# The last two blocks of the modulation row move from the projections to the transition before the expert loop

### What does this kernel compute?

```python
mod_x = (silu_c @ w_mod[l] + b_mod[l])[:, None, :]
mod_c = (silu_c_ctx @ w_mod[l] + b_mod[l])[None, None, :]
sh1, sc1, g1, sh2, sc2, g2 = jnp.split(mod_x, 6, axis=-1)
...
hx = rms_norm(x, attn_pre_norm[l]) * (1 + sc1) + sh1
hc = rms_norm(ctx, attn_pre_norm[l]) * (1 + csc1) + csh1
ox, oc = token_mixing(hx, hc, w_in[l], ...)
x = x + g1 * rms_norm(ox, attn_post_norm[l])
hx = rms_norm(x, ffn_pre_norm[l]) * (1 + sc2) + sh2
fx = hierarchical_moe(hx, w_group[l], b_group[l], w_router[l], b_router[l],
                      w_gate[l], w_up[l], w_down[l])
x = x + g2 * rms_norm(fx, ffn_post_norm[l])
```

### What does the change do?

The chunks of blocks 10 and 11 no longer stand around the last projection turn. Their 2 MB pieces of w_mod are loaded after attention, into memory that later holds expert weights; the SiLU column that they need is copied aside at the start (`late_silu`). Chunk 10 stands ahead of the last tile's transposes in the transition, its spread behind that tile's logits, chunk 11 after the first step of routing, its spread behind the position matmuls. VectorE multiplies the two halves of g2 after the routing. The row goes through bank 4, the spreads through banks 5 and 6. The loads of expert slots 0, 3 and 5, issued before after attention, are issued later, each behind a wait on the late blocks.

```diff
--- before.py
+++ after.py
@@ -127,9 +127,10 @@
     rope_tmp = [at(f"rope_tmp{g}", [P, 10, HD], F32, (76 + 4 * g) * KB) for g in range(2)]
     KS = at("KS", [P, KVH, 2, 2 * HD], F32R, 84 * KB)
     gains = at("gains", [P, 10, HD], F32, 88 * KB)
-    modrow = at("modrow", [P, CHUNK], F32, 88 * KB + 2560 + 2048)
-    spad = at("spad", [P, KD, 32], F32, 88 * KB + 2560 + 4096)
-    ctx_tmp = at("ctx_tmp", [P, 2, HD], F32, 88 * KB + 2560 + 4096 + 1024)
+    spad = at("spad", [P, KD, 32], F32, 88 * KB + 2560)
+    ctx_tmp = at("ctx_tmp", [P, 2, HD], F32, 88 * KB + 2560 + 1024)
+    modrow = at("modrow", [P, CHUNK], F32, 94 * KB)
+    late_slot = [at(f"late_slot{j}", [P, KD, CHUNK], F32, o * KB) for j, o in enumerate((0, 48))]
     PT = [at(f"PT{j}", [P, 2, NKB, SEQ], F32, o * KB) for j, o in enumerate((70, 0))]
     mix_tmp = at("mix_tmp", [P, D], F32, 64 * KB)
     junk = at("junk", [P, D], F32, 72 * KB)
@@ -217,6 +218,7 @@
     modcol = keep("modcol", [P, 4, 2, KD], F32)
     NS = 6 + 8 + 4 + 4 + 4
     ss = keep("ss", [P, NS], F32)
+    late_silu = keep("late_silu", [P, KD], F32)
     ms = keep("ms", [P, NS], F32)
     rstd = keep("rstd", [P, NS], F32)
     bss = keep("bss", [P, 10], F32)
@@ -290,7 +292,9 @@
         TURN = [0, 1, NT, 2, 3, NT + 1]
         LAST_TURN = len(TURN) - 1
         MODS = {1: 4, 4: 8}
-        SHADOW = {2: 6, 5: 10}
+        SHADOW = {2: 6}
+        LATE = (NMOD - 2, NMOD - 1)
+        LATE_BANK = {LATE[0]: 5, LATE[1]: 6}
         BANKS = [3 if ti < NT else 2 for ti in TURN]
         ROPED = [sum(2 if ti < NT else 1 for ti in TURN[:t]) for t in range(len(TURN))]
         STK = {}
@@ -390,8 +394,14 @@
             load_mod(3)
             load_w_in(range(KD // 2, KD))
             sp.dma_start(xin[:, NT:, :], ctx_tok[0].rearrange("(t p) d -> p t d", p=P)).then_inc(ctx_in, 16)
-            for i in range(4, NMOD):
+            for i in range(4, LATE[0]):
                 load_mod(i)
+
+            def load_late(n):
+
+                sp.dma_start(late_slot[n][:, :, :],
+                             w_mod[0][:, LATE[n] * CHUNK:(LATE[n] + 1) * CHUNK].rearrange("(k p) n -> p k n", p=P)
+                             ).then_inc(wmod_in[mod_slot(LATE[n])], 16)
 
             def load_half(i, pair):
 
@@ -416,16 +426,22 @@
             sp.dma_start(wout[:, :, :], w_out[0].rearrange("(k p) n -> p k n", p=P)).then_inc(w_out_in, 16)
             sp.wait_ge(sc_done, len(UNITS))
             sp.dma_start(x1[:, :, :], x[0].rearrange("(t p) d -> p t d", p=P)).then_inc(x_again, 16)
+            load_late(1)
             sp.wait_ge(av_done, 8)
-            for j in (0, 3, 5):
-                load_slot(j, 0)
+            load_late(0)
             sp.wait_ge(proj_done[1], NT)
             load_slot(2, 0)
+            sp.wait_ge(mod_done, LATE[0] + 1)
+            load_slot(0, 0)
             sp.wait_ge(x1_ready, NT)
             load_slot(1, 0)
+            sp.wait_ge(mod_done, LATE[1] + 1)
+            load_slot(3, 0)
             sp.wait_ge(parts_ready, NT)
             sp.wait_ge(ffn_sq, NT)
             load_slot(4, 0)
+            sp.wait_ge(modx_done, LATE[1] + 1)
+            load_slot(5, 0)
             with sp.Fori(1, PAIRS) as p:
                 for i in range(12):
                     sp.wait_ge(slot_used[i], p)
@@ -483,6 +499,31 @@
                         last = mm(PS[:, 7, 2 * b:2 * b + 2], modrow[:, b * P:(b + 1) * P], sel(i, 2),
                                   start=True, stop=True)
                 last.then_inc(modx_done, 1)
+
+            def late_chunk(n):
+
+                i = LATE[n]
+                pe.wait_ge(wmod_in[mod_slot(i)], 16 * ((i - 4) // 2 + 2))
+                if n:
+                    pe.wait_ge(modrow_ready, i)
+                else:
+                    pe.wait_ge(spad_ready, 3)
+                    pe.wait_ge(ta_ready, NT)
+                for kk in range(2):
+                    for g in range(4):
+                        k = 2 * g + kk
+                        last = mm(PS[32 * g:32 * g + 32, 4, :], late_silu[:, k:k + 1].to_broadcast([P, 32]),
+                                  late_slot[n][:, k, :], start=(kk == 0), stop=(kk == 1))
+                last.then_inc(mod_done, 1)
+
+            def late_spread(n):
+
+                i = LATE[n]
+                pe.wait_ge(modrow_ready, i + 1)
+                if n:
+                    pe.wait_ge(sum_ready, NT)
+                mm(PS[:, LATE_BANK[i], :], sel(i, 1).to_broadcast([P, P]), modrow[:, :], start=True, stop=True
+                   ).then_inc(modx_done, 1)
 
             def x_transposes(ks):
 
@@ -612,6 +653,7 @@
 
                 pe.wait_ge(small_in, SMALL)
                 pe.wait_ge(pn_ready, sum(BANKS))
+                pe.wait_ge(modx_taken, LATE[0])
                 for k in range(KD):
                     last = mm(PS[:, 3, 0:NG + NE], modcol[:, 2, 0, k:k + 1].to_broadcast([P, P]), wr[:, k, :],
                               start=(k == 0), stop=(k == KD - 1))
@@ -632,7 +674,7 @@
             head_transposes(LAST_TURN)
             pe.wait_ge(stk_evac[0], stk_count(len(STK), 0))
             pe.wait_ge(stk_evac[1], stk_count(len(STK), 1))
-            pe.wait_ge(modx_taken, NMOD)
+            pe.wait_ge(modx_taken, LATE[0])
 
             pe.wait_ge(bf_ready, 1)
 
@@ -790,9 +832,12 @@
                     logits(ti - 2)
                 out_project(ti, 1)
             logits(NT - 2)
+            late_chunk(0)
             h2_transposes(NT - 1)
             logits(NT - 1)
-
+            late_spread(0)
+            pe.wait_ge(gdiff, 1)
+            late_chunk(1)
 
             pe.wait_ge(mask_ready, 1)
             for ti in range(NT):
@@ -802,7 +847,7 @@
             for tj in range(NT):
                 last = mm(PS[:, 3, NT * NE:(NT + 1) * NE], onesb[:, :], maskb[:, tj, :], start=(tj == 0), stop=(tj == NT - 1))
             last.then_inc(pos_done, 1)
-
+            late_spread(1)
 
             SCAT_BANKS = (5, 6, 7, 0, 1, 5, 6, 7)
 
@@ -928,6 +973,7 @@
             gather(0, 1)
             pe.wait_ge(route_ready, 1)
             fullest = pe.value_load(cmax[0:1, 0:1], min_val=0, max_val=SEQ)
+            pe.wait_ge(modx_taken, NMOD)
             pairs_of(0)
             sums(0)
             with pe.If(fullest > CAP):
@@ -963,7 +1009,7 @@
                 act.wait_ge(mod_done, mod_turn(i) + 1)
                 if mod_turn(i):
                     act.wait_ge(modx_done, mod_turn(i))
-                fn(modrow[0:98, :], PS[0:98, 6, :], ACT.Copy).then_inc(modrow_ready, 1)
+                fn(modrow[0:98, :], PS[0:98, 4 if i in LATE else 6, :], ACT.Copy).then_inc(modrow_ready, 1)
 
             for ti in range(NT):
                 if ti:
@@ -972,6 +1018,8 @@
                 fn(junk_in[:, :], xin[:, ti, :], ACT.Square, accum_out=ss[:, S_IN + ti:S_IN + ti + 1]).then_inc(in_sq, 1)
             act.wait_ge(in_rstd, 2)
             fn(xin[:, 3, :], xin[:, 3, :], ACT.Copy, scale=rstd[:, S_IN + 3:S_IN + 4]).then_inc(xn_ready, 1)
+            act.wait_ge(spad_ready, 1)
+            fn(late_silu[:, :], spad[:, :, 0], ACT.Copy).then_inc(spad_ready, 1)
             for k in range(1, KD, 2):
                 act.wait_ge(xt_done, k + 1)
                 fn(hT[:, k, 0:SEQ], PS[:, k % 6, :], ACT.Copy).then_inc(xta_out, 1)
@@ -1134,6 +1182,8 @@
                 fn(junk[:, :], x1[:, ti, :], ACT.Square,
                    accum_out=ss[:, S_FFN + ti:S_FFN + ti + 1]).then_inc(ffn_sq, 1)
                 act.wait_ge(ffn_rstd, ti + 1)
+                if ti == NT - 1:
+                    mod_row(LATE[0])
                 fn(xhigh[:, ti, :], x1[:, ti, :], ACT.Copy, scale=rstd[:, S_FFN + ti:S_FFN + ti + 1]).then_inc(high_cut, 1)
                 if ti + 1 < NT:
                     mix_a(ti + 1)
@@ -1141,6 +1191,7 @@
 
             act.wait_ge(gdiff, 1)
             fn(gexp[:, :, :], g1t[:, :, :], ACT.Exp).then_inc(gexp_ready, 1)
+            mod_row(LATE[1])
             act.wait_ge(d21_ready, 1)
             fn(e21[:, :], mt_[:, :], ACT.Exp).then_inc(e21_ready, 1)
 
@@ -1224,7 +1275,7 @@
                 if part in (2, 5):
                     g = (g1p if part == 2 else g2p)[:, half * CHUNK:(half + 1) * CHUNK]
                     dve.wait_ge(rowgain_in, 32)
-                    tt(g, PS[:, 7, :], g, ALU.mult).then_inc(modx_taken, 1)
+                    tt(g, PS[:, LATE_BANK[i] if i in LATE else 7, :], g, ALU.mult).then_inc(modx_taken, 1)
                     return
                 which = {0: 0, 1: 1, 3: 2, 4: 3}[part]
                 for who in range(2):
@@ -1599,6 +1650,8 @@
             dve.wait_ge(route_ready, 1)
             fullest = dve.value_load(cmax[0:1, 0:1], min_val=0, max_val=SEQ)
             dve.wait_ge(zeroed, 4)
+            mod_take(LATE[0])
+            mod_take(LATE[1])
             one_round(0)
             cp(bss[:, 1:2], bss[:, 1:2]).then_inc(last_split, 1)
             with dve.If(fullest > CAP):
```

### What did one profiled run look like?

One profiled execution on the slowest core, in us unless ns is written; L12 is line 12 of the kernel. 1 busy time (PEld: TensorE's weight loads), 2 busy tenths in 40 slices (PEclk: granted clock), 3 DMA queues, 4 the chain that ended last, 5 costly groups with the idle time before them and its releaser, 6 DMA issues.

```text
span 925.7 us, 11604 instructions
## 1 busy us (share of the span) xinstructions
PE 868.7 (94%) x4131; PEld 441.6 (48%) x4131; DVE 413.0 (45%) x758; ACT 257.0 (28%) x536; POOL 41.6 (4%) x70
## 2 busy tenths in 40 slices
PE   3999999799999999959999999999999999999996
PEld 2445645555666545544445444444444445434532
DVE  2117443767777713353434343433343334333435
ACT  3034222576566523211210121012111111111102
POOL 2101011000000001030000000000000000000002
PEclk9999999999999999959999999999999999999998
DMA  9985413400000170077999999999999999999993
GB/s 326 384 324 193 172 41 142 181 2 1 1 1 1 69 296 1 2 270 261 381 394 389 397 397 391 393 397 397 388 396 397 394 390 397 397 390 394 397 395 120
DMA packets 104584, 246.67 MB, mean 266 GB/s; under 512 B 5844, under 2 KB 6044, under 8 KB 104552
## 3 DMA queue, kind: packets, MB, share of 16 engines
q1 hardware_dynamic: 103712, 244.36, 70.3%
q0 software_dynamic: 528, 1.28, 0.5%
q10 hardware_dynamic: 312, 0.60, 0.2%
HBM read 244.13 MB, written 2.10 MB: 266 GB/s over the span
## 4 chain that ended last, share of the span: by engine, by line
PE 90%; DVE 4%; ACT 3%; issue 2%; DMA 1%; SPq 0%; POOL 0%; DVEq 0%; ACTq 0%
PE PS L847 24%; PE PS L905 12%; PE PS L598 6%; PE PS L739 6%; PE PS L513 5%; PE PS L691 4%; PE PS L835 4%; PE PS L816 3%; PE PS L817 3%; PE PS L836 3%; PE PS L675 3%; PE PS L463 2%; PE PS L826 2%; PE PS L656 2%; ACT Pb L1089 2%
## 5 line engine op out<-in xcount | busy, mean ns | idle before, releaser
L847 PE MATMUL PS<-slot,xT 128*64 128x512 f32 x1024 | 226.2, 594 | 1.1 <-DVE xT L1537 1.1
L847 PEld LDWEIGHTS PS<-slot,xT 128*64 128x64 f32 x1024 | 71.8, 137 | 143.5 <-issue 143.5
L1553 DVE TENSOR_TENSOR acc<-PS,acc 128x512 f32<-128x512 f32 x128 | 80.5, 680 | 99.7 <-PE PS L836 99.7
L905 PE MATMUL PS<-slot,hidT 128*64 128x512 f32 x512 | 116.7, 598 | 0.8 <-DVE hidT L1576 0.8
L905 PEld LDWEIGHTS PS<-slot,hidT 128*64 128x64 f32 x512 | 34.1, 136 | 64.3 <-issue 63.3
L1150 ACT ACTIVATE xg<-PS 128x512 f32<-128x512 f32 x16 | 9.6, 600 | 197.0 <-PE PS L817 197.0
L598 PE MATMUL PS<-win,hT 128*128 128x512 f32 (+1 forms) x160 | 57.7, 511 | 0.0
L1089 ACT ACTIVATE Pb<-PS,nm 128x768 f32<-128x768 f32 (+2 forms) x64 | 52.4, 819 | 19.2 <-DVE nm L1389 18.6
L835 PE MATMUL PS<-yH,MT 128*128 128x512 f32 x136 | 57.5, 423 | 0.0
L739 PE MATMUL PS<-wout,oT 128*128 128x512 f32 x128 | 56.5, 594 | 0.8 <-ACT oT L1067 0.8
L1359 DVE COPY PT<-PS 128x512 f32<-128x512 f32 (+2 forms) x64 | 37.8, 591 | 39.3 <-PE PS L677 38.8
(11 more groups left out here) (222 smaller groups left out, 1028.9 us busy)
## 6 DMA issues: line engine op xcount, KB each, us to landing
slot<-in_w_gate SPq DMA_DIRECT2D x128, 512.0 KB, 11.3
slot<-in_w_up SPq DMA_DIRECT2D x128, 512.0 KB, 11.4
slot<-in_w_down SPq DMA_DIRECT2D x64, 1024.0 KB, 13.3
mslot<-in_w_mod SPq DMA_DIRECT2D x12, 2048.0 KB, 10.3
win<-in_w_in SPq DMA_DIRECT2D x8, 768.0 KB, 15.6
wout<-in_w_out SPq DMA_DIRECT2D x1, 4096.0 KB, 12.9
xin<-in_x SPq DMA_DIRECT2D x2, 1024.0 KB, 6.7
x<-in_x SPq DMA_DIRECT2D x1, 2048.0 KB, 7.7
```

The lines of the kernel that those rows point to most:

```text
L847: last = mm(PS[CAP * e:CAP * (e + 1), 3 + m, :], xT[:, k, CAP * e:CAP * (e + 1)], slot[j][:, e, k % 4, :], start=(k == 0), stop=(k == KD - 1))
L905: last = mm(PS[CAP * e:CAP * (e + 1), 6 + n, :], hidT[:, f, CAP * e:CAP * (e + 1)], down_slot(4 + f // 2)[:, e, f % 2, n * 512:(n + 1) * 512],
L1553: tt(a, PS[:, (5, 6, 7, 0, 1, 5, 6, 7)[s], :], a, ALU.add).then_inc(acc_added, 1)
```

### How long did it take before?

| | before |
|---|---|
| median of 3 runs | 926.53 us (925.37 to 926.88) |
| profiled execution | 927.49 us |
| its span | 925.7 us |
| PE busy | 868.7 us (94%) |
| DVE busy / ACT busy | 413.0 us (45%) / 257.0 us (28%) |
| PE share of the chain that ended last | 90% |
| mean DMA rate over the span | 266 GB/s |

### What was predicted before the run?

The prediction took PE to set the time at both ends of the change. From 926.5 us it added 1.1 for the projections and took off 2.4 for the transition: 925.2 us, range 921.5 to 929.0.

### Faster or slower?

About level: a run takes 0.19% more time than it did.

The change made the kernel slightly slower: 928.54 us median of 11 runs (926.66 to 929.54) against 926.2 us before (925.29 to 928.38), a ratio of 1.0019 with a 95% interval of 1.001 to 1.0027 (the two medians alone give 1.0025). The profiled execution took 928.22 us, its span is 926.3 us. Of them, one of the kernel before (1154.46 us) and one with slot 5 early (1148.95 us) ran at a mean granted clock of 0.75 and are left out of the ratios.

The account below looks back on a forecast made before the run.

Parts of the forecast that it names:

- The step that failed: Expert weights: loads issued later still arrive before use, and the expert loop is unchanged; no time was put on it.
- the removal is hidden: End of projections: 7.17 us of projection ends near 162.2, then PE idles about 4.5 us, waiting for VectorE's split of KS.
- the cost of the gap: Between projections and head transposes: the 4.5 us gap halves the clock; this end costs about 1 us net.
- the half clock: Behind the new gap: the 12 transposes of 1.53 us and their followers run at half clock, 2 us lost.
- a removed spread and row copy: Behind 166.67 us: ScalarE's 0.60 us row copy and a spread leave the path, 0.9 us gained.
- The transition: Ahead of the last transposes: the late chunk fills the 2.69 us gap; if it keeps the clock, routing starts 2.4 us earlier.
- the gathers to stay as cold as before: First gathers after routing: probably as cold as now, a granted clock of 0.60 over 411 to 417 us.
- The way to slower that the prediction named: Half clock lasts into first attention units, costing 4 to 5 us, and transition clock isn't kept: 930 us; slower overall 0.20.

### Why was the prediction wrong?

The prediction was 925.2 us, with 921.5 to 929.0 as its range, and faster or the same as the likely outcomes; the measured 928.54 us lies in the range, but on the other side of the 926.2 us before, and the change is a small loss and not a small gain.

**The step that failed** was the sentence that weights loaded later still arrive before their use and that the expert loop is unchanged. It holds for the first twelve pairs, in which PE waited for no slot. But the loads form one stream of 16 pairs. The stream needs 31.9 us per pair (12.58 MB at 394 GB/s), PE 30.67 us, so a delay at the head of the stream isn't absorbed: it comes back at the tail once the head start is used up. The change delayed the end of the first pair's loads from before 416 us to about 425.8 us (an estimate from 11.88 MB moved by 424 us), 6.4 us behind the first reload request, since slots 0, 3 and 5 could no longer be filled right after attention. PE's distance from pair to pair rose from 30.67 to 31.75, 31.94 and 31.94 us in the last three, a loss of 3.6 us, with waits for DMA ahead of its matmuls that the kernel before doesn't have. This is the main cause of the measured outcome. With the first load of slot 5 put back to its early place (and that of slot 4 put last in exchange), and the rest of the change kept, PE's matmuls waited for no slot, the last pairs kept 30.67 us, and the kernel took 925.48 us in place of 928.54. With nothing of the modulation moved and only the first loads made late, the kernel before took 934.11 us against 926.87 in the same session, with 6.1 us lost in five of its last pairs.

**The projections: right that the removal is hidden, the cost of the gap too high.** The prediction said that PE would idle about 4.5 us; it idled 4.46. It said that the clock would fall, and the mean granted clock was 0.66 over 165 to 170 us (part of it at 1.2 and part at 2.4 GHz), where it had been 1.00. The 16 transposes behind the gap took 3.54 us; before, the first 12 took 1.53 and the next four 0.65. I had put the net cost at about 1.1 us. Attention started at 174.72 us, before at 174.78, and since the kernel after was already 0.27 us ahead at 153 us, the cost is 0.2 us. The clock was back at full by 170 us, and the end of this stretch hangs on VectorE's last split of KS, which started at 171.75 us and before at 171.64; PE waited 0.50 us for it. So neither the 2 us put down for the half clock nor the 0.9 us put down for a removed spread and row copy showed at its full size.

**The transition: right, and the size about right.** The late chunk ahead of the last transposes kept the clock at 1.00 from 392 to 408 us, and the 16 logit matmuls took 1.98 us instead of 3.63. The prediction had the routing 2.4 us earlier; it came 2.2 us earlier (the gathers started at 408.94 against 411.16 us), and the loop 3.1 us earlier. The further 0.9 us is luck of this profile: the prediction took the gathers to stay as cold as before, but the clock came back after 6 of the 16 gathers instead of 10, while with the same work ahead of them and slot 5 loaded early it came back after 14. With filler matmuls in this gap, and nothing else changed, the kernel before took 925.23 us, against 926.87 in the same session (ratio 0.9985, interval 0.9972 to 0.9999): the gain needs only the kept clock, and not the moved modulation.

**The way to slower that the prediction named** didn't happen: it was a cold clock lasting into attention, with 930 us. The real one was in the stretch that it took to be unchanged.

What stays open is part of the size. The two profiled spans differ by 0.6 us and the medians by 2.3 us. A sooner return of the clock in the transition can help only a kernel whose end PE sets, which may widen the difference on the median; that wasn't tried. The executions on record fit it in part. In the second session of the kernel before, the seven with a mean granted clock of 0.988 took 925.6 to 926.3 us and those with 0.982 to 0.986 took 926.5 to 928.4 us; its profile, at 0.985, is one of the latter. The 11 executions of the kernel after, at 0.988 to 0.993, show no such order (929.32 us at 0.988, 926.66 at 0.991, 928.66 at 0.993). But the four executions with all first loads late do show it (932.95 us at 0.987, 935.55 at 0.982), though PE waits for slots there, so the cause stays open.

### What carries over to other kernels?

Where a loop streams weights at nearly the rate of the compute, compare the two per pass over all passes, and not only the arrival of the first buffers: here 31.9 us of transfer against 30.67 us of PE make every delay of the prefetch ahead of the loop cost its full time at the end, once the slack is gone. A loop without a single wait for data can be close to being bound by it: first loads that ended 6.4 and 8.8 us behind the first reload request cost 3.6 and 6.1 us here, so by estimate the first wait comes when they are about 2.7 us behind. Work taken off an engine that next waits for another gained nothing here and cooled the clock (0.66 over 5 us), while filler in a gap that had cooled it gained 1.6 us on the medians.

### What did the runs show of the hardware that was not expected?

The moment at which the clock comes back differs from run to run for the same work, in mid-kernel too. The gathers of the first pair are 16 matmuls, and after the idle stretch ahead of them the first ones run at half clock. This is where the kernel after changed over:

```profile
411.21 0.63 PE L862 MATMUL PS<-xlow,M 128*128 128x512 f32 x1
411.63 0.47 PE L861 MATMUL PS<-xhigh,M 128*128 128x512 f32 x1
411.95 0.39 PE L862 MATMUL PS<-xlow,M 128*128 128x512 f32 x1
```

It ran 6 of the 16 cold, at half clock (from 408.94 to 411.63 us). The changed kernel with slot 5 early ran 14 cold (from 408.27 to 414.38 us), though PE's work ahead of its gathers is the same. The kernel before ran 10 cold, with all first loads late 9, and with the filler matmuls 14. At 0.43 us from start to start when cold and 0.23 when warm, eight matmuls more are 1.6 us of the loop's start from one profile to the next. The Trainium skill, TensorE: Matmul & The Clock Gate, Part 1, says that the number of cold matmuls at the start of a kernel varies between runs of the same kernel. The traces agree, behind an idle stretch in mid-kernel, with 6 and 14 for the same work and with 10 and 9 for the same work. For a kernel like this one it means that a difference of 1 to 2 us between two profiles is to be checked against the medians.

The rate of the weight stream hardly moved over the loop: 394 GB/s from 454 to 780 us, where PE never waited, and 394 GB/s from 780 to 876 us, where it did. The DMA share of the windows was 1.04 in both, so a busy DMA row doesn't tell whether PE waits for it; the distance from pair to pair does.
